# Hybrid decoder layer on eight cores: the turning of x, the masks, an FFN reload and an evacuation rearranged

### What does this kernel compute?

```python
h = LN0(x) * (1 + scale1) + shift1
q, k, v, zu, zv = split(h @ w_in)
u, gv = gelu(zu), layer_norm(gelu(zv), g, b)
A = softmax_with_sink(where(mask, rotary(q) @ rotary(k).T * 64**-0.5, -inf)) @ v   # window 128
B = u * (tril(w_s) @ gv + b_s)                                                     # chunks of 128
x = LN1(alpha * x + gate1 * (concat(A, B) @ w_o))
h = LN0(x) * (1 + scale2) + shift2
x = LN2(alpha * x + gate2 * ((silu(h @ w_gate) * (h @ w_up)) @ w_down))
```

### What was edited?

The turning of x (eight transposes) becomes two calls of four: the first ahead of the turning of the mixed rows, the second behind it. A mask becomes eight matmuls on 64 rows and 256 columns each, in place of four on 128 rows and 512 columns, alternating between the two halves of the array, and the scores alternate in the same way. The mask tables lie in SBUF in another layout, two of them in another region. The reload of tile 2 for the FFN is issued at position 15, ahead of the store of tile 12, instead of at position 16 behind the store of tile 13. ScalarE evacuates the turned x of the next tile ahead of the norm of the gating values.

```diff
@@ -140,7 +140,7 @@
     trilT = din("trilT", [2, 128, 128])
     bsr = din("bsr", [2, 8, 128])
     hind = din("hind", [64, 512])
-    masks = din("masks", [4, 128, 128])
+    masks = din("masks", [128, 4, 2, 128])
     m01c = din("m01c", [128, 8])
     posf = din("posf", [128, 18])
     invf = din("invf", [128, 8])
@@ -255,6 +255,7 @@
         badaT_sb = WA.take(48)
         posb = WA.take(18)
         invb = WA.take(8)
+        mask_once = WA.take(512, BF16).rearrange("p (m u n) -> p m u n", m=2, u=2)
         trl = WA.take(256, BF16).rearrange("p (g t) -> p g t", g=2)
         vrow = WA.take(D)[0:4, :]
         vsel = WA.take(512)[0:4, :].rearrange("p (v n) -> p v n", v=4)
@@ -298,7 +299,7 @@
         RR = Region("RR", 12288)
         sgu_gb = RR.take(D)
         wsT_sb = RR.take(1024, BF16).rearrange("p (h t) -> p h t", h=8)
-        mask_sb = RR.take(512, BF16).rearrange("p (m n) -> p m n", m=4)
+        mask_sb = RR.take(512, BF16).rearrange("p (m u n) -> p m u n", m=2, u=2)
         xinb.append(RR.take(D))
         ind = RR.take(512, BF16)[0:64, :]
         RRf = RR.t[:].bitcast(F32)
@@ -468,6 +469,8 @@
                     load_x(p + 2)
                 if p + 1 == PREP_FOR[0]:
                     load_xa(0)
+                if p + 1 == PREP_FOR[2]:
+                    load_xa(2)
                 if p == NPOS:
                     load_xa(3)
                     load_xa(4)
@@ -488,9 +491,8 @@
                     e.dma_start(out=vwin, in_=kvf[:, 128:256]).then_inc(d_okv, 16)
                 if mixed(p - 2):
                     store_x1(p - 3)
-                for q in (1, 2):
-                    if p == max(PREP_FOR[q - 1] + 1, PREP_FOR[q] - 1):
-                        load_xa(q)
+                if p == PREP_FOR[0] + 1:
+                    load_xa(1)
                 if p == SMP:
                     e.wait_ge(s_gv, 1)
                     e.dma_start(out=sgv, in_=gvf).then_inc(d_osgv, 16)
@@ -615,7 +617,8 @@
             for n, (a, b) in enumerate(((0, 768), (768, INW))):
                 e.dma_start(out=w_in_sb[:, :, a:b], in_=w_in[:, a:b].rearrange("(k p) n -> p k n", p=128)).then_inc(d_win[n], 16)
             terms_x(0)
-            e.dma_start(out=mask_sb, in_=masks.rearrange("m p n -> p m n")).then_inc(d_mask, 16)
+            e.dma_start(out=mask_once, in_=masks[:, 0:2, :, :]).then_inc(d_mask, 16)
+            e.dma_start(out=mask_sb, in_=masks[:, 2:4, :, :]).then_inc(d_mask, 16)
             e.dma_start(out=wsT_sb, in_=wsT[0]).then_inc(d_wsT, 16)
             e.dma_start(out=trl, in_=trilT.rearrange("g p t -> p g t")).then_inc(d_trl, 16)
             e.dma_start(out=ind, in_=hind).then_inc(d_ind, 16)
@@ -720,16 +723,19 @@
                                        rhs=siluT[:, k, :], start=(k == 0), stop=(k == 7))
                 ins.then_inc(s_adamm, 1)
 
-            def transpose_x(p):
-                e.wait_ge(s_xn, p + 1)
-                if p > 1:
-                    e.wait_ge(s_gl, p - 1)
+            def transpose_x(p, half):
+                if half == 0:
+                    e.wait_ge(s_xn, p + 1)
+                    if p > 1:
+                        e.wait_ge(s_gl, p - 1)
+                        if p - 1 in ADA_IN:
+                            e.wait_ge(s_ada, ADA_NO[ADA_IN[p - 1][-1]])
+                elif p > 1:
                     e.wait_ge(s_gu, p - 1)
-                    if p - 1 in ADA_IN:
-                        e.wait_ge(s_ada, ADA_NO[ADA_IN[p - 1][-1]])
-                for c in range(8):
+                for c in range(4 * half, 4 * half + 4):
                     ins = e.transpose(out=tb(p, c), in_=xn[:, c * 128:(c + 1) * 128], identity=ident[:])
-                ins.then_inc(s_xT, 1)
+                if half:
+                    ins.then_inc(s_xT, 1)
 
             def project(c0, w, out):
                 for k in range(8):
@@ -777,9 +783,17 @@
                     ins = e.transpose(out=bankbf(7)[:, n * 128:(n + 1) * 128], in_=ckb[:, r * 8 + n, :], identity=ident[:])
                 ins.then_inc(s_kTcp, 1)
 
-            def mask(b, mk):
-                return e.matmul(out=b, lhsT=ident[:], rhs=mask_sb[:, mk, :].unsqueeze(1).broadcast_to([128, 4, 128]),
-                                start=False, stop=True)
+            def mask(n, mk):
+
+                table = mask_once if mk < 2 else mask_sb
+                for half in range(2):
+                    for kvh in range(2):
+                        r = slice(kvh * 64, (kvh + 1) * 64)
+                        out = bank(1 + 2 * kvh + n).rearrange("p (g q) -> p g q", g=4)
+                        ins = e.matmul(out=out[:, :, half * 64:(half + 1) * 64], lhsT=table[r, mk % 2, half, :],
+                                       rhs=ident[r, r].unsqueeze(1).broadcast_to([64, 4, 64]), start=False, stop=(half == 1))
+                        if half and mk % 2:
+                            ins.then_inc(s_sc, 1)
 
             def scores(p):
 
@@ -787,7 +801,7 @@
                 if p > 1:
                     e.wait_ge(s_tsg, p - 1)
                 else:
-                    e.wait_ge(d_mask, 16)
+                    e.wait_ge(d_mask, 32)
                 if p - 1 in PREP:
                     e.wait_ge(s_h2d, PREP[p - 1] + 1)
                 t = tile_of(p)
@@ -797,21 +811,21 @@
                     for kvh in range(2):
                         r = slice(kvh * 64, (kvh + 1) * 64)
                         e.matmul(out=bank(1 + 2 * kvh), lhsT=qkTs[r, 512:640], rhs=qkTs[r, 0:512], start=True, stop=False)
-                        for s in range(16):
+                    for s in range(16):
+                        for kvh in range(2):
+                            r = slice(kvh * 64, (kvh + 1) * 64)
                             e.matmul(out=bank(2 + 2 * kvh)[:, s * 32:(s + 1) * 32], lhsT=kTc[r, s, :], rhs=qTs[r, s, :],
                                      start=True, stop=True)
+                    mask(0, 1)
+                    return
+
+                for n in range(2):
                     for kvh in range(2):
-                        mask(bank(1 + 2 * kvh), 3).then_inc(s_sc, 1)
-                    return
-
-                for kvh in range(2):
-                    r = slice(kvh * 64, (kvh + 1) * 64)
-                    for n in range(2):
+                        r = slice(kvh * 64, (kvh + 1) * 64)
                         e.matmul(out=bank(1 + 2 * kvh + n), lhsT=qkT[r, (t - 1 + n) % 2, 512:640], rhs=qkT[r, t % 2, 0:512],
                                  start=True, stop=False)
-                for kvh in range(2):
-                    mask(bank(1 + 2 * kvh), 0 if t == 1 else 1)
-                    mask(bank(2 + 2 * kvh), 2).then_inc(s_sc, 1)
+                mask(0, 0 if t == 1 else 2)
+                mask(1, 3)
 
             def values(p):
 
@@ -977,8 +991,10 @@
                     e.wait_ge(s_ada, ADA_NO[c - 2])
                 ada_mod(c, 2 + c % 2)
                 if c == 2:
-                    transpose_x(0)
-            transpose_x(1)
+                    transpose_x(0, 0)
+                    transpose_x(0, 1)
+            transpose_x(1, 0)
+            transpose_x(1, 1)
             spread(0)
             spread(1)
             project_qkv(0)
@@ -1025,12 +1041,14 @@
                     e.wait_ge(s_h2d, 3)
                     e.wait_ge(s_gu, NQ)
                     gate_up(0, 0)
+                if p + 1 < NPOS:
+                    transpose_x(p + 1, 0)
                 if late:
                     transpose_mix(p - 1)
                 if p == NPOS:
                     gate_up(0, 1)
                 if p + 1 < NPOS:
-                    transpose_x(p + 1)
+                    transpose_x(p + 1, 1)
                 if early:
                     scores(p)
                 if late:
@@ -1242,11 +1260,11 @@
                     silu(0, 0)
                 if late:
                     copy_mix_t(p - 1)
+                if p + 1 < NPOS:
+                    evac_x(p + 1)
                 if early:
                     norm_gv(p)
                     table(AF.Exp, 1)
-                if p + 1 < NPOS:
-                    evac_x(p + 1)
                 if early:
                     exps(p)
                     table(AF.Gelu_apprx_tanh if p + 1 < NPOS else AF.Silu, 0)
@@ -1738,7 +1756,8 @@
         m["ck"] = np.ascontiguousarray(ckw[0, c * 16:(c + 1) * 16].reshape(16, 128, 128))
         m["cv"] = np.ascontiguousarray(cvw[0, c * 16:(c + 1) * 16].reshape(16, 128, 128))
         mp0 = maskP if hf == 1 else maskNone
-        m["masks"] = np.ascontiguousarray(np.stack([mp0, maskP, maskC, maskS], 0))
+        mt = np.stack([mp0, maskS, maskP, maskC], 0).transpose(2, 0, 1).reshape(2, 64, 4, 128).transpose(1, 2, 0, 3)
+        m["masks"] = np.ascontiguousarray(np.concatenate([mt, mt], 0))
         pos = np.zeros((128, 18), f32)
         pos[:, 0] = hf * 2048 - 128 + np.arange(128)
         for i in range(16):
```

### Where does the old version spend its time?

One profiled execution on the slowest core, in us unless ns is written; L12 is line 12 of the kernel. 1 busy time (PEld: TensorE's weight loads), 2 busy tenths in 40 slices (PEclk: granted clock), 3 DMA queues, 4 the chain that ended last, 5 costly groups with the idle time before them and its releaser, 6 DMA issues.

```text
span 871.8 us, 15379 instructions; the slowest of 8 cores (862.4 to 871.8 us)
## 1 busy us (share of the span) xinstructions
PE 783.3 (90%) x5161; PEld 435.9 (50%) x5161; DVE 430.4 (49%) x912; ACT 336.4 (39%) x581; POOL 255.4 (29%) x348
## 2 busy tenths in 40 slices
PE   0267989998899896999999999999999999999995
PEld 0223445544454453555546654665466546654872
DVE  3311476767676776542355325532653165316416
ACT  2134668887686886523202310231023102210210
POOL 1413268766666755542010001000100010001001
PEclk9996999999999999899999999999999999999998
DMA  9999949991239992499714001400140013002201
GB/s 148 153 170 188 147 91 176 189 184 52 89 108 182 184 215 63 115 194 204 123 57 161 1 1 60 159 1 1 64 155 2 1 66 128 1 1 73 74 2 48
DMA packets 49110, 87.83 MB, mean 101 GB/s; under 512 B 9973, under 2 KB 30165, under 8 KB 49002
## 3 DMA queue, kind: packets, MB, share of 16 engines
q0 software_dynamic: 34128, 37.49, 31.3%
q1 hardware_dynamic: 14906, 49.37, 17.2%
HBM read 105.99 MB, written 20.32 MB: 145 GB/s over the span
## 4 chain that ended last, share of the span: by engine, by line
PE 67%; DMA 11%; DVE 7%; issue 5%; ACT 4%; POOL 4%; DVEq 0%; SPq 0%; POOLq 0%; ACTq 0%
PE ps L951 17%; PE ps L924 16%; PE ps L928 16%; PE ps L736 7%; DMA RX<-w_up 3%; DMA W<-w_in 3%; PE ps L889 3%; DMA RX<-xp 2%; PE ps L709 2%; DVE RX L1446 1%; DVE ps L1442 1%; DMA expsink<-sinks 1%; PE ps L781 1%; POOL RX L589 1%; DMA x1d<-RX 1%
## 5 line engine op out<-in xcount | busy, mean ns | idle before, releaser
L1191 ACT ACTIVATE sg<-ps 128x384 f32<-128x384 f32 (+1 forms) x132 | 62.2, 472 | 330.9 <-PE ps L924 330.9
L1471 DVE TENSOR_TENSOR RH<-sg,ps 128x384 bf16<-128x384 f32 (+1 forms) x132 | 70.0, 531 | 174.1 <-PE ps L928 134.1
L951 PE MATMUL ps<-W,RH 128*128 128x512 bf16 x704 | 152.9, 379 | 0.0
L736 PE MATMUL ps<-W,RH 128*128 128x512 bf16 (+1 forms) x552 | 123.5, 376 | 7.1 <-ACT RH L1076 4.3
L951 PEld LDWEIGHTS ps<-W,RH 128*128 128x128 bf16 x704 | 68.8, 98 | 82.4
L549 POOL TENSOR_SCALAR rsP<-mvP 128x1 f32<-128x1 f32 x17 | 14.6, 861 | 292.4 <-DVE mvP L1274 286.0
L924 PE MATMUL ps<-RH,RX 128*128 128x384 bf16 (+1 forms) x528 | 93.1, 320 | 1.3 <-DMA RX<-w_up 0.8
L928 PE MATMUL ps<-RH,RX 128*128 128x384 bf16 (+1 forms) x528 | 92.4, 318 | 0.0
L928 PE MATMUL ps<-RH,WA 128*128 128x384 bf16 (+1 forms) x528 | 91.9, 317 | 0.0
L924 PE MATMUL ps<-RH,WA 128*128 128x384 bf16 (+1 forms) x528 | 91.9, 317 | 0.0
L736 PEld LDWEIGHTS ps<-W,RH 128*128 128x128 bf16 x552 | 54.2, 103 | 64.4 <-issue 25.3
(11 more groups left out here) (170 smaller groups left out, 983.9 us busy)
## 6 DMA issues: line engine op xcount, KB each, us to landing
RX<-w_ada POOLq DMA_DIRECT2D x12, 1024.0 KB, 24.5
RR<-x1d SPq DMA_DIRECT2D x24, 512.0 KB, 3.4
x1d<-RX SPq DMA_DIRECT2D x17, 512.0 KB, 7.2
yp<-RR SPq DMA_DIRECT2D x15, 512.0 KB, 2.7
RX<-xp SPq DMA_DIRECT2D x12, 512.0 KB, 6.2
xa<-x1d SPq DMA_DIRECT2D x10, 512.0 KB, 4.9
W<-w_down POOLq DMA_DIRECT2D x1, 3584.0 KB, 34.7
WA<-w_gate POOLq DMA_DIRECT2D x1, 2816.0 KB, 27.6
```

The costliest lines, as they stand in the source:

```text
L736: ins = e.matmul(out=out[:, 0:w], lhsT=hT[:, k, :], rhs=w_in_sb[:, k, c0:c0 + w], start=(k == 0), stop=(k == 7))
L951: ins = e.matmul(out=bank(b + half), lhsT=hidT[:, f, t * 128:(t + 1) * 128], rhs=wd_sb[:, f, half * 512:(half + 1) * 512], start=(f == 0), ...
L1191: e.activation(out=sg[:, (f % 2) * 384:(f % 2) * 384 + N], in_=bank(2 * (f % 2))[:, 0:N], func=AF.Silu).then_inc(s_si, 1)
L1471: e.tensor_tensor(out=hidT[:, f, 0:N], in0=sg[:, (f % 2) * 384:(f % 2) * 384 + N], in1=bank(2 * (f % 2) + 1)[:, 0:N], op=ALU.mult).then_in ...
```

### How fast was the old version?

| | us |
|---|---|
| fastest of the runs | 873.17 |
| the profiled execution's own time | 873.73 |
| its span (slowest core, 5) | 871.8 |
| TensorE busy | 783.3 (90%) |
| VectorE busy | 430.4 (49%) |
| ScalarE busy | 336.4 (39%) |
| GpSimd busy | 255.4 (29%) |

### Did it help?

The kernel now needs 0.94% less time.

The changed kernel took 866.49 us (median of 13 runs, 863.82 to 874.38), the kernel before 877.23 us (13 runs, lowest 873.17). Four of the 13 runs of before were disturbed (940 us and more); against the other nine, whose median is 875.03 us, the ratio is 0.9906, 95% interval 0.988 to 0.9932: about 8 us or 0.9% faster. Forecast were 857.0 us, with a range of 849 to 866; the measured time lies just above it.

The account below looks back on a forecast made before the run. The prediction took TensorE to bound the mixer, up to about 361 us, with the FFN untouched. Terms of 7, 3, 4 and 5 us sum to 19, less 2 to 3 given back: 857.0 us against 873.7, range 849 to 866.

Parts of the forecast that it names:

- less 2 to 3: Mixer positions bound by VectorE or by a load of x: give back 2 to 3 us of the 19 us sum.
- the masks and scores: Mixer, up to the output projection: half masks in alternation and alternated scores save 0.45 us per position, 16 positions, 7 us.
- the turning of x in halves: After project_u: half of the transposes, 0.3 us, fill TensorE's wait for the gelu that frees bank 0; 3 us.
- the earlier evacuation: First projection waited for the evacuation 4 times, 4.3 us; evacuating ahead of the gating norm takes 4 us back.
- the reload: At 349 us: loading ahead of the store removes most of the rotation wait and slow matmuls; 5 us, up to 7.
- what it does there counts in full: Mixer stage, up to about 361 us: TensorE is the bound, so its work there counts in full.
- TensorE stands still for little: Middle position of the mixer loop, about 17.5 us: TensorE is hardly idle, taken as showing it is the bound.
- the later gating values: Mixer, after the evacuation moves ahead: gating values come 1.5 us later, but had over 4 us.
- The middle position of the loop: Mixer loop: a middle position takes about 17.5 us.
- the way to the other side: Store waits a norm longer, buffer reuse stalls VectorE, every position loses 0.6 us: 885 us; chance of slower 0.03.

### Why was the prediction right in direction and too large?

The forecast was 857.0 us, from a sum of 19 us less 2 to 3: 7 us for the masks and scores, 3 for the turning of x in halves, 4 for the earlier evacuation, 5 for the reload. Measured were 866.49 us and 8 us of gain. **The main cause of the gain is the reload of tile 2, issued ahead of a store: alone it made the kernel 5.8 us faster (ratio 0.9934, where the whole change has 0.9906).** The masks, the turning and the evacuation together add the remaining 2 to 3 us. **The main cause of the shortfall is that TensorE does not set the pace of the mixer alone:** the saving on the masks stops at ScalarE's evacuation (1.5 us instead of 7 when the masks were changed alone), and putting the evacuation earlier delays a gelu through GpSimd (2.4 us lost when it was changed alone). The two together bring 3.5 us more than the sum of the parts; with the reload's 5.8 that makes 8.4 us, about what was measured.

**The reload: right, in size too.** It was put at 5 us, up to 7, and alone it measured 5.8. The load of tile 2 had stood in the SyncE queue behind a store that was not ready; VectorE waited 7.07 us for it (core 6) ahead of a closing norm and the rotation of q and k, and TensorE 4.96 to 5.68 us for that rotation. The clock was part of the cost. In the 5 us from the end of that wait on TensorE was granted half its clock, 0.50, the level of 1.2 GHz (core 5; the last three columns are granted clock, DMA share and GB/s), and after the change, on core 6, where the wait was 0.38 us, it had 1.00, that of 2.4 GHz. Before:

```profile
349.00:354.00 5.00, 4.70 (x21) 2.55 (x22) 3.96 (x13) 2.31 (x3) 3.21 (x4) 0.50 0.11 31
```

After:

```profile
345.00:348.00 3.00, 3.00 (x29) 1.92 (x29) 2.45 (x7) 2.00 (x4) 2.09 (x1) 1.00 0.15 44
```

**The masks: the duration was right, the step "what it does there counts in full" was wrong.** This is the step that failed: the prediction held that TensorE is the bound in the mixer, so that what it is spared there comes off the time in full. Masks and scores are 0.44 us shorter in a position (forecast 0.45). But the 7 us that 16 positions should bring were 1.5 us when the masks were changed alone (ratio 0.9983, interval up to 1.0001). The masks lie on TensorE between the turning of x and the first projection of the next tile. Beside them ScalarE copies the mixed rows, waits for GpSimd, norms the gating values, loads a table and only then evacuates the turned x which that projection reads. In the kernel before, at position 4 of core 1, the evacuation ended at 137.21 us and the projection began 0.25 us later, at 137.46; TensorE was busy until shortly before (0.16 us idle), and yet had no slack against ScalarE. With the masks alone the projection again began 0.25 us behind the evacuation, and the stretch from the start of the scores to that projection took 5.19 us instead of 5.20, now with a wait of 0.58 us in it. With the evacuation early as well it took 4.44 us, and the masks then bring 5.0 us of the 7 (ratio 1.0028 with the evacuation alone, 0.9971 with both). The prediction took "TensorE stands still for little" for "TensorE sets the pace". What else kept the masks' saving from the end is in part open: changed alone, they also lengthened TensorE's waits for the rotation on VectorE, by 1.4 us in all.

The Trainium skill, in "TensorE: Matmul & The Clock Gate", section "Measured speedup vs the span model", reports a speedup of 3.07x for four row tiles packed into the array. Here two halves of the rows in alternation made the masks 1.6 times as fast (0.88 to 0.54 us, start to start), which agrees in kind.

**The evacuation ahead of the gating norm: wrong sign as a part of its own.** It was put at 4 us of gain, and alone it made the kernel 2.4 us slower (ratio 1.0028). It does remove waits in ordinary positions, and it is what lets the masks' saving through: both together gave 0.9971 where the sum of the parts is 1.0011. The 4 us were the sum of four waits on one core (4.3 us), and 2.35 us of them were one wait at position 1; with the evacuation early 0.40 us of it was left, and waits of 1.19 and 0.76 us, for the exponentials and the rotation, came right behind. The cost was looked for at the wrong reader. The prediction asked whether the gating matmul would wait for the later gating values, and it did not. The one that waits is the next closing norm, further on along a chain through GpSimd and ScalarE. The changed kernel from position 13 to 14, core 6:

```profile
284.38 1.51 ACT L1094 ACTIVATE RH<-ps,modT 128x128 bf16<-128x128 bf16 x4
...
285.76 0.83 ACT L1180 ACTIVATE RH<-RH,nmrg,rstdg 128x512 f32<-128x512 f32 x1
...
286.80 1.27 POOL L603 TENSOR_TENSOR RH<-RH,RR 128x512 f32<-128x512 f32 x1 [2.28 <-ACT RH L1180]
...
292.68 0.98 POOL L544 DMA_DIRECT2D RX<-w_gate  x1 [0.22 <-issue]
...
293.66 0.88 POOL L544 DMA_DIRECT2D RX<-w_up  x1
...
294.52 0.89 POOL L544 DMA_DIRECT2D RX<-w_gate  x1
...
295.50 0.22 POOL L551 TENSOR_SCALAR rstd<-mv 128x1 f32<-128x1 f32 x1
...
296.97 1.24 ACT L1214 ACTIVATE RX<-RX,nmr,rstd 128x1024 f32<-128x1024 f32 x1 [2.39 <-POOL nmr L559]
...
298.11 0.58 ACT L1169 ACTIVATE RH<-ps 128x512 f32<-128x512 f32 x1
...
298.83 0.38 PE L736 MATMUL ps<-ident,RH 128*128 128x128 bf16 x4 [1.65 <-ACT RH L1169]
```

Read from the top: the evacuation (L1094) delays the norm (L1180), GpSimd stands 2.28 us until it can apply the gain (L603), then it has the terms of two norms and three weight issues to do in its order, and so comes late to the terms of the closing norm (L551 at 295.50). ScalarE's program has that closing norm (L1214) ahead of the gelu of v (L1169), and TensorE waits 1.65 us for the gelu. The kernel before at the same place, core 6:

```profile
281.72 0.82 ACT L1162 ACTIVATE RH<-RH,nmrg,rstdg 128x512 f32<-128x512 f32 x1
...
283.05 1.28 POOL L601 TENSOR_TENSOR RH<-RH,RR 128x512 f32<-128x512 f32 x1 [1.09 <-ACT RH L1162]
...
283.35 3.40 PE L889 MATMUL ps<-W,RH 128*128 128x512 bf16 x15
...
283.96 1.49 ACT L1076 ACTIVATE RH<-ps,modT 128x128 bf16<-128x128 bf16 x4
...
293.23 1.24 ACT L1196 ACTIVATE RX<-RX,nmr,rstd 128x1024 f32<-128x1024 f32 x1 [0.61 <-POOL nmr L557]
...
294.37 0.58 ACT L1151 ACTIVATE RH<-ps 128x512 f32<-128x512 f32 x1
```

With the old order the gelu starts 11.0 us after the output projection (294.37 less 283.35), with the new one 13.3 us (298.11 less 284.84). Putting the norm first at positions 6 and 13 alone brought this step back from 18.89 to 16.87 us and left the ordinary ones at their gain. That shows the order to be the cause of this loss. In the step from 6 to 7, which had gone from 14.9 to 15.9 us, it did not help (16.0 us); the cause there and what is best stay open.

The Trainium skill, in "PSUM — Partial Sum Buffer", section "Engine vs sequencer instructions", says that the queues of ScalarE, VectorE and GpSimd are strictly first in, first out. The rows agree: ScalarE stood idle for 2.39 us until the closing norm could start, and the gelu of v ran only behind it.

**The turning in halves: the wait shrank, the end did not move.** It was put at 3 us. TensorE's wait for the gelu of u fell from 0.45 or 0.55 us to 0.22 us in most positions. It was not run alone; but masks and evacuation together (0.9971) times the reload alone (0.9934) make 0.9905, where the whole change has 0.9906, and the reload alone times the masks alone (0.9983) makes 0.9917, where the changed kernel with the old order on ScalarE has 0.9911. The ordinary steps are the same without it and with it (medians 14.43 and 14.43 us from 4 to 5, 13.52 and 13.46 from 10 to 11). So by subtraction next to nothing is left for it, within an uncertainty of some 3 us. In the step from 12 to 13 the wait fell from 0.55 to 0.22 us, but the turning of q and k began 9.1 us into the step instead of 8.9, and the step is only 0.1 us shorter (17.01 for 17.11 us).

Two smaller points. The middle position of the loop was put at 17.5 us; that is the step from 12 to 13 (17.61 us), with 3.61 us of gate matmuls in it, and a plain one takes 14.0 to 15.5. And the way to the other side that was feared, a stalled store, did not happen: with the reload alone no step grew by more than 0.3 us.

### What carries over to other kernels?

A wait that isn't in the profile is not slack: before work on a busy engine is counted in full, look when the other inputs of its next instruction became ready, and take the smaller of the two margins as the gain. A change of order on one engine is to be followed through the in-order programs of all engines, to the next instruction that reads anything queued behind it, at the position with the most extra work. A load that queues behind a store it does not need is worth a look at first, and where the wait it causes also costs the clock, the slower matmuls behind the wait count too.

### What did the runs show of the hardware?

Eight half-array products of 64 rows and 256 columns, alternating between the two row halves with a weight load each, took 0.54 us, against an estimate of 0.43 us if the pairs overlapped wholly (eight times 256 columns at the rate of the output projection, 16 matmuls of 512 columns in 3.62 us with 0.38 us for the last, so 0.216 us for 512, halved). Four of 64 rows and 512 columns took 0.54 us with two on one half after the other, and 0.44 us in alternation. Behind waits of about 3 us of TensorE the clock was at times lost and at times not. In the changed kernel on core 6, after a wait of 2.78 us, eight matmuls took 3.41 us at a granted clock of 0.53, and after one of 3.00 us 3.17 us at 0.58, near the level of 1.2 GHz. In the kernel before on core 5, after one of 2.98 us, they took 1.89 us at 1.00, the level of 2.4 GHz. At the wait of 3 us around 112 us, four of the eight cores kept their 1.89 us in the kernel before, and none did in the changed one (3.00 to 3.53 us). What decides it stays open.
